# Hybrid decoder block on 8 cores: row sums on TensorE, blocks turned by DMA, joined scores, own Sigmoid and Silu, new orders

## The chip, the cores and the metric

One Trainium2 chip, all 8 NeuronCores, one launch. Each core works on its own 512 of the 4096 rows; no core waits for another. The time is that of the slowest core, in device microseconds (us). A core has TensorE (PE, with its weight loads as PEld), VectorE (DVE), ScalarE (ACT), GpSimd (POOL) and SyncE (SP), which here only issues DMAs. The engines run their lists in order and meet at semaphores.

## The reference, cut to what matters

```python
h = rms_norm(x, g_in)
qa, ka, va, za, qb, kb, vb, zb, a_lr, gate_a, gate_b = split(h @ w_in)      # D_IN = 4880 columns
# branch A: sliding-window attention, 8 query heads, 2 key heads, window 128, learned sinks
oa = sliding_window_gqa_sinks(rope(qa), rope(ka), va, sinks) * silu(za)
# branch B: gated linear attention, 4 heads, 64 x 128 state, chunks of 64
log_a = log_sigmoid(a_lr @ w_alpha_up + b_alpha) / 16
ob = gla_chunked(qb, kb, vb, log_a)          # the state runs over ALL earlier rows
ob = ob * rsqrt(mean(ob * ob) + eps) * g_gla_norm * silu(zb)
merged = sigmoid(gate_a) * (oa @ w_out_a) + sigmoid(gate_b) * (ob @ w_out_b)
out = rms_norm(x + merged @ w_o, g_final)
```

## The kernel before

A core owns 4 blocks of 128 rows and also reads the 28 blocks before them, since it builds the state of branch B at its first row by itself: 32 blocks of 128 x 1024 in all. Products run in fp16 with three passes (high x high, high x low, low x high), so each operand is split into a high and a low half: ScalarE writes the high half (`s`: x16[..][:, 0]), VectorE the low one (L1013). In such a product a block is the stationary side and must stand with its columns on the partitions: it is "turned", by TensorE (`t`, L856, 16 transposes of 128x128 a block into two PSUM banks) and copied out by ScalarE (L803) and VectorE (L1020).

Weights come in 14 chunks of 1024 rows and 512 columns (2 MB; the first, `wkey`, has 272). A chunk's way: SP loads it into `stage`; ScalarE squares it with a running sum (L506, `wq`); VectorE adds the 8 sums of a row (L512); GpSimd adds over the 128 partitions with PARTITION_ALL_REDUCE (L516, `chunk_over_rows`); VectorE makes a power-of-two scale of it (L446 to L523); then the split `wh`: high rows by ScalarE (even ones, L530) and VectorE (odd ones, L533), low rows by VectorE (L541), but rows 1 and 5 by GpSimd (`POOL_LO`, L550 and L553). Every product of the chunk waits until all 8 rows are split.

First phase (to 434 us): for each of the 28 earlier blocks, a chain with one PSUM bank (KEYS): `k` (24 matmuls of 272 columns) -> copies `kev` -> `ar`, `a` (a small transpose) -> `z` -> softplus `zx` -> `l` (GpSimd halves, L752 and L754) -> `c` (running decay sums, L908 and L913, and `ek`, L833) -> GpSimd `kw` (L761 to L766) -> `m` (12 matmuls of 512 columns, L922), which adds the block to a sum in banks 4 to 7. `k` of the next block waits for `zs` of this one, since both use bank KEYS. Between these stand `u` (24 matmuls of 512 columns, L559): 5 chunks times the 4 own blocks. Silu of the 1024 gate columns is composed of clamp, Exp, Ln, maximum, Exp and a product over DVE, ACT and POOL.

Second phase (434 us to the end): four chunks of gates `g` (C_GA0 to C_GB1, 4 blocks each), each turned into a sigmoid by a composed way (`gc` copy, `gm` clamp on POOL L1299, `gx` Exp and Ln on ACT L1384 and L1386, `gl` maximum on DVE L1719, `gs` Exp on ACT L1391), and for each own block b: `T` turns q, k and the GLA parts, `S` the attention scores (L1565 on 128 rows for the high half of the keys, L1566 on 64 rows for the low half, 32 matmuls of 128 columns), `Z` forget logits, `P` turned probabilities, `V` values, `GS`, `KT`, `GO`, `INC` the linear attention. Then `to` (turned branch outputs, L1497), `y` (two output projections), `tm` and `f` (last projection), and the final norm.

What each engine does in which order is written out by hand in lists of step names (`FIRST_ORDER`, `ORDER`); the ring of PSUM banks 0 and 1 follows a planned order (`Slots`).

Of the kernel before, what the change touches and what calls it, by code (L numbers as in the profile page):

```python
# [19 lines left out]
ALU = mybir.AluOpType  # L20
# [7 lines left out]
RADD = bass.bass_isa.ReduceOp.add  # L28

NCORES = 8  # L30
P = 128
# [32 lines left out]
POOL_LO = (1, 5)  # L64
PASSES = ((0, 0), (0, 1), (1, 0))
XR, X16R = 6, 5
# [20 lines left out]


def first_order():

    chunks = (C_KVQ, C_ZA, C_ZB, C_QA, C_VB)

    place = {(c, t): 3 + (NB * i + t) * (NPRE - 1) // (NB * len(chunks)) for i, c in enumerate(chunks)
             for t in range(NB)}
    at = {}
    for f, c in [(place[c, 0], c) for c in chunks] + [(NPRE, C_GA0)]:
        for o, step in ((-4, ("wq", c, 0)), (-4, ("wq", c, 1)), (-3, ("ws", c)), (-3, ("wh", c, 0)),
                        (-2, ("wh", c, 1)), (-2, ("wh", c, 2)), (-1, ("wh", c, 3)), (-1, ("wl", c + 1))):  # L100
            at.setdefault(f + o, []).append(step)
        for t in range(NB):
            if c < C_GA0:
                at.setdefault(place[c, t], []).append(("u", c, t))
    at.setdefault(3 + NB, []).append(("uh", 0, 0))
    for t in range(NB):
        for o, step in ((0, 0), (1, 1), (2, 2), (2, 3)):
            at.setdefault(15 + 4 * t + o, []).insert(0, ("silu", t, step))
    for i in range(5):
        at.setdefault(5 + i, []).append(("ang", i))  # L110
    for t in range(-1, NB):
        at.setdefault(14 if t < 0 else 21 + t, []).append(("rope", t))
    order = [("xl", 0), ("wl", C_KB)] + [("xl", n) for n in range(1, XR)]
    order += [("x", 0), ("wq", C_KB, 0), ("r0", 0), ("r1", 0), ("wq", C_KB, 1), ("r2", 0), ("ws", C_KB), ("x", 1),
              ("r0", 1), ("r1", 1), ("s", 0), ("wh", C_KB, 0), ("wh", C_KB, 1), ("t", 0), ("r2", 1), ("s", 1),
              ("x", 2), ("r0", 2), ("r1", 2), ("te", 0), ("wh", C_KB, 2), ("t", 1), ("wh", C_KB, 3), ("r2", 2),
              ("x", 3), ("r0", 3), ("r1", 3), ("wl", C_KVQ), ("x", 4)]
    for n in range(NX + 2):
        j = n - NB
        late = [i for i in at.get(j, []) if i[0] in ("u", "uh")]  # L120
        early = [i for i in at.get(j, []) if i not in late]
# [1891 lines left out]
```

## Time and profile before

| | |
|---|---|
| time before, median of 2 runs | 774.06 us (773.31 to 774.8) |
| the profiled execution | 763.43 us; its slowest core, 4, spans 761.7 us |
| spans of the cores | 748.4 to 761.7 us |
| busy on core 4: PE, PEld, DVE, ACT, POOL | 635.6 (83%), 356.5, 463.2 (61%), 419.2 (55%), 272.3 us (36%) |
| chain that ended last | PE 31%, DVE 5%, ACT 2%, POOL 2% |
| DMA | 50.65 MB, the main queue 18.7% of 16 engines' span |

A busy PE is not PE at its peak, since the ends of matmuls are modelled and the clock granted to it changes. So the profile is read by what PE waits for, and by how far apart equal matmuls start.

### The profile page before, as it was taken

How to read it: one execution, taken by the hardware profiler on the slowest of the kernel's cores; microseconds unless marked ns; L12 is line 12 of the kernel's file. 1: busy time of each engine (PE TensorE's matmuls, PEld its weight loads, DVE VectorE, ACT ScalarE, POOL GpSimd, SP SyncE). 2: the span in 40 equal slices, each digit the busy share in tenths (PEclk: the TensorE clock that was granted, in tenths of full speed). 3: DMA queues.
4: the chain of work that ended last, by engine and by line, in shares of the span. 5: the costliest groups of instructions: out<-in, count | busy, mean ns of one | idle time of the engine just before them, and what ended most of it. 6: DMA issues, size and time to landing. Idle time of an engine off the chain costs nothing. (4 is left out here: it accounts for less than half of the span.)

```text
span 761.7 us, 11029 instructions; the slowest of 8 cores (748.4 to 761.7 us)
## 1 busy us (share of the span) xinstructions
PE 635.6 (83%) x3769; PEld 356.5 (47%) x3769; DVE 463.2 (61%) x1125; ACT 419.2 (55%) x980; POOL 272.3 (36%) x327
## 2 busy tenths in 40 slices
PE   0675894999789969969878999999889887799796
PEld 0554551656456545536435464454544544344342
DVE  1745734774275456437656348677768879687534
ACT  4975573357347654654642355865568668245403
POOL 2102522514162135236655414233152431732431
PEclk9997997999999989989988988787877878788777
DMA  7531310051032001400302001103020021304002
GB/s 225 156 123 57 139 57 28 1 193 57 1 133 89 29 29 33 162 0 1 111 1 111 0 2 60 52 0 112 1 111 1 1 111 57 138 1 166 0 1 110
DMA packets 10979, 50.65 MB, mean 66 GB/s; under 512 B 1990, under 2 KB 2092, under 8 KB 7596
## 3 DMA queue, kind: packets, MB, share of 16 engines
q1 hardware_dynamic: 10924, 49.95, 18.7%
q8 instruction: 30, 0.49, 0.3%
q14 instruction: 25, 0.20, 0.1%
HBM read 47.81 MB, written 2.10 MB: 66 GB/s over the span
## 5 line engine op out<-in xcount | busy, mean ns | idle before, releaser
L559 PE MATMUL bank<-wbuf,hTo 128*128 128x512 f16 x1152 | 294.2, 421 | 10.3 <-POOL wbuf L553 5.6
L559 PEld LDWEIGHTS bank<-wbuf,hTo 128*128 128x128 f16 x1152 | 121.4, 106 | 169.8 <-issue 102.0
L559 PE MATMUL bank<-wkey,hTr 128*128 128x272 f16 x648 | 85.6, 292 | 1.4 <-DVE zs L1048 1.4
L922 PE MATMUL bank<-x,kw 128*128 128x512 f16 x336 | 81.8, 397 | 5.3 <-POOL kw L766 5.3
L559 PEld LDWEIGHTS bank<-wkey,hTr 128*128 128x128 f16 x648 | 65.4, 103 | 17.6 <-issue 2.9
L541 DVE SCALAR_TENSOR_TENSOR wbuf<-stage,wgi,wbuf 128x512 f16<-128x512 f32 x72 | 65.7, 940 | 8.7 <-ACT wbuf L530 3.9
L550 POOL TENSOR_SCALAR stage<-stage,wgi 128x512 f32<-128x512 f32 (+1 forms) x28 | 51.1, 1826 | 31.7 <-DVE wbuf L533 23.9
L856 PE MATMUL bank<-ident,x 128*128 128x128 f16 x512 | 38.3, 232 | 26.5 <-DVE x L1013 23.3
L922 PEld LDWEIGHTS bank<-x,kw 128*128 128x128 f16 x336 | 33.7, 102 | 43.8 <-issue 6.2
L516 POOL PARTITION_ALL_REDUCE wall<-wsum x14 | 5.6, 402 | 134.6 <-DVE wsum L512 91.9
L1013 DVE SCALAR_TENSOR_TENSOR x<-xin,rstd,x 128x1024 f16<-128x1024 f32 x32 | 41.8, 1310 | 12.7 <-ACT x L795 12.6
L761 POOL TENSOR_TENSOR kw<-kpre,ek 128x256 f32<-128x256 f32 x28 | 22.0, 785 | 74.9 <-ACT ek L833 60.4
L803 ACT ACTIVATE hTr<-bank 128x1024 f16<-128x1024 f16 x27 | 27.4, 1016 | 37.7 <-PE bank L856 37.6
L856 PEld LDWEIGHTS bank<-ident,x 128*128 128x128 f16 x512 | 33.9, 104 | 29.6 <-issue 23.0
L506 ACT ACTIVATE wbuf<-stage,gain_in 128x512 f16<-128x512 f32 x64 | 45.2, 709 | 2.2 <-DMA stage<-w_chunks 2.2
L795 ACT ACTIVATE x<-xin,rstd 128x1024 f16<-128x1024 f32 x32 | 36.3, 1143 | 16.1 <-PE bank L922 8.9
L530 ACT ACTIVATE wbuf<-stage,wgi 128x512 f16<-128x512 f32 x48 | 32.1, 711 | 23.2 <-DVE wgi L523 22.8
L752 POOL CAST la<-la 128x256 f16<-128x256 f32 x28 | 17.0, 608 | 64.7 <-DVE la L1055 64.7
L913 PE MATMUL bank<-la,triN 128*128 128x256 f16 x56 | 11.8, 296 | 32.8 <-POOL la L754 32.8
L833 ACT ACTIVATE ek<-bank 128x256 f32<-128x256 f32 x28 | 10.6, 378 | 48.9 <-PE bank L913 48.9
L1048 DVE TENSOR_SCALAR zs<-bank 128x256 f32<-128x256 f32 x28 | 11.8, 423 | 40.4 <-PE bank L898 40.4
L785 ACT ACTIVATE junk<-xin 128x1024 f16<-128x1024 f32 x32 | 33.6, 1049 | 3.6 <-DMA xin<-x_blocks 3.3
(308 smaller groups left out, 1142.8 us busy)
## 6 DMA issues: line engine op xcount, KB each, us to landing
stage<-w_chunks SPq DMA_DIRECT2D x26, 1024.0 KB, 7.9
xin<-x_blocks SPq DMA_DIRECT2D x32, 512.0 KB, 6.2
sg<-x_own SPq DMA_DIRECT2D x4, 512.0 KB, 4.8
out<-o SPq DMA_DIRECT2D x4, 512.0 KB, 2.6
stage<-w_keys SPq DMA_DIRECT2D x2, 544.0 KB, 5.4
brn<-g_final SPq DMA_DIRECT2D x1, 512.0 KB, 10.4
up<-kw SPq DMA_DIRECT2D x3, 8.5 KB
up<-up SPq DMA_DIRECT2D x2, 8.5 KB
```

The costliest lines, as they stand in the source:

```text
L506: last = act.activation(dump[k], raw(c)[:, k, :], ACT.Square, scale=gains(c)[:, k:k + 1], accum_out=wsq[:, c, k:k + 1])
L530: eng.activation(w[:, 0, k, :], raw(c)[:, k, :], ACT.Copy, scale=wgi[:, c, k:k + 1]).then_inc(s_whi[0], 1)
L541: last = dve.scalar_tensor_tensor(w[:, 1, k, :], raw(c)[:, k, :], wgi[:, c, k:k + 1], w[:, 0, k, :], ALU.mult, ALU.subtract)
L550: pool.tensor_scalar(raw(c)[:, k, :], raw(c)[:, k, :], wgi[:, c, k:k + 1], None, ALU.mult).then_inc(s_wps, 1)
L559: last = pe.matmul(o, lhs[:, l, k0 + k, :], rhs[:, r, k0 + k, cols], start=k == n == 0, stop=k == kn - 1 and n == 2)
L761: pool.tensor_tensor(kw[:, :], kpre[n % 3][:, :], ek[n % 2][:, :], ALU.mult).then_inc(s_kw, 1)
L785: act.activation(junk[:, :], xin[n % XR][:, :], ACT.Square, accum_out=ss[:, i]).then_inc(s_xss, 1)
L795: act.activation(x16[n % X16R][:, 0, :], xin[n % XR][:, :], ACT.Copy, scale=rstd[:, i]).then_inc(s_xhi, 1)
L803: act.activation(turned(n)[:, 0].rearrange("p k t -> p (k t)"), bank16(SLOTS1.bank(key + (0,))), ACT.Copy).then_inc(s_emp["A"], 1)
L856: last = pe.transpose(o[:, k * P:(k + 1) * P], x16[key[1] % X16R][:, part, k * P:(k + 1) * P], ident16[:, :])
L922: last = pe.matmul(bank[4 + 2 * p + half][:, :], kw16[n % 2][:, l, p * P:(p + 1) * P], xs[:, r, half * 512:(half + 1) * 512], start=n == i ...
L1013: dve.scalar_tensor_tensor(x16[n % X16R][:, 1, :], xin[n % XR][:, :], rstd[:, i], x16[n % X16R][:, 0, :], ALU.mult, ALU.subtract).then_inc ...
```

## The change

The profile's lines are those of before; names are the same.

- `chunk_over_rows` leaves GpSimd: TensorE multiplies the 128x8 sums by a matrix of ones (`wr`, 8 columns), VectorE reduces the result from PSUM. PARTITION_ALL_REDUCE is gone.
- `POOL_LO` is empty: VectorE makes all low rows.
- Blocks 5 to 31 are turned by a DMA transpose issued by SP (`dt`), from x16 straight into a ring of 4 `hTr`; TensorE still turns blocks 0 to 4. Of the branch outputs, 3 of 4 are turned by DMA too (`ot`).
- Chunk loads are cut in quarters; the first product of a chunk waits for the split row by row (`fresh`).
- Scores: the low keys fill 128 rows (zeros in the other head's half), own and previous block stand side by side, so 16 matmuls of 256 columns replace 32 of 128.
- ScalarE's own Silu and Sigmoid, batched in one step each (`ang:4`, `sg:0`, `sg:1`), with two table loads around each.
- Shorter reciprocal roots (2 or 3 DVE operations for 4), a product less in the tail, and all orders written anew.

```diff
-POOL_LO = (1, 5)
+POOL_LO = ()
-XR, X16R = 6, 5
+XR, X16R, HTR = 5, 5, 4
...
-        def chunk_sum(dve, c):
-            dve.wait_ge(s_wsq, 2 * (c + 1))
-            dve.tensor_reduce(wsum[:, c:c + 1], wsq[:, c, :], AX.X, ALU.add).then_inc(s_wsum, 1)
-
-        def chunk_over_rows(pool, c):
-            pool.wait_ge(s_wsum, c + 1)
-            pool.partition_all_reduce(wall[:, c:c + 1], wsum[:, c:c + 1], P, RADD).then_inc(s_wall, 1)
...
+        def chunk_over_rows(pe, c, place):
+
+            pe.wait_ge(s_wsq, 2 * (c + 1))
+            if c == 0:
+                pe.wait_ge(s_one_col, 1)
+            return pe.matmul(place[:, 0:KT], gain_one[:, 0:1].broadcast_to([P, P]), wsq[:, c, :], start=True,
+                             stop=True)
...
+                    elif kind == "dt":
+                        sp.wait_ge(s_xhi, n + 1)
+                        sp.wait_ge(s_xlo, n + 1)
+                        if n - HTR > NB:
+                            x_turned(sp, n - HTR)
+                            sp.wait_ge(s_kp, n - HTR - NB + 1)
+                        sp.dma_start(turned(n)[:, :, :, :].rearrange("p a k t -> p (a k) t"),
+                                     x16[n % X16R][:, :, :].rearrange("p a d -> p (a d)"),
+                                     transpose=True).then_inc(s_xT[(n - NB - 1) % HTR], 16)
...
+                        act.preload_act_table_set("silu_and_others")
...
+                        for own in range(NB):
+                            for c in (C_ZA, C_ZB):
+                                emptied(act, ("u", c, own))
+                            act.activation(proj[own][:, ZAC:NA], proj[own][:, ZAC:NA], ACT.Silu).then_inc(s_sl, 1)
                         act.preload_act_table_set("natural_log_exp_and_others")
...
-                        for g in range(KVH):
-                            rows = slice(g * HD, (g + 1) * HD)
-                            for bk, v in (((4, 6)[g], n % 2), ((5, 7)[g], 1 - n % 2)):
-                                for j in range(GRP):
-                                    o = bank[bk][:, j * P:(j + 1) * P]
-                                    pe.matmul(o, qs[:, g, j, :], ks[v][:, g, :], start=True, stop=False)
-                                    last = pe.matmul(o, qs[rows, g, j, :], kl[v][rows, :], start=False, stop=True)
-                                last.then_inc(s_sc, 1)
+                        for hd in range(HEADS):
+                            g, j = divmod(hd, GRP)
+                            o = bank[4 + hd // 2][:, hd % 2 * 2 * P:(hd % 2 + 1) * 2 * P]
+                            pe.matmul(o, qs[:, g, j, :], both_hi[:, g].rearrange("p v t -> p (v t)"), start=True,
+                                      stop=False)
+                            last = pe.matmul(o, qs[:, g, j, :], both_lo[:, g].rearrange("p v t -> p (v t)"),
+                                             start=False, stop=True)
+                            if hd % 2:
                                 last.then_inc(s_sc, 1)
...
+                    elif kind == "sg":
+
+                        for c in SIDES[n]:
+                            for u in range(NB):
+                                emptied2(act, ("g", c, u))
+                        act.preload_act_table_set("sigmoid_and_others")
+                        for a in range(2):
+                            gates = sg0[:, :, a, :] if n == 0 else proj[a][:, 0:NB * 512]
+                            act.activation(gates, gates, ACT.Sigmoid).then_inc(s_sg, 1)
+                        act.preload_act_table_set("natural_log_exp_and_others")
```

TensorE in the middle of the first phase. Before, a step of one earlier block (`t` is the row with `ident,x`, `k` the one with `wkey`, `m` the one with `kw`):

```order
165 L856 MATMUL bank<-ident,x_1 128x128 x16
166 L559 MATMUL bank<-wkey,hTr 128x272 x24
167 L908 MATMUL bank<-la_0,triT 128x256 x2
168 L913 MATMUL bank<-la_1,triN 128x256 x2
169 L559 MATMUL bank<-wbuf,hTo 128x512 x24
170 L891 MATMUL bank<-ident_b,a 102x128
171 L922 MATMUL bank<-x_3,kw_1 128x512 x12
```

And now, where all of chunks 1 to 4 are done and nine blocks stand without any `u`:

```order
142 L442 MATMUL bank<-wkey,hTr 128x272 x24
143 L806 MATMUL bank<-x_1,kw_1 128x512 x12
144 L775 MATMUL bank<-ident_b,a 102x128
145 L782 MATMUL bank<-up,aTp 128x256
146 L792 MATMUL bank<-la_1,triT 128x256 x2
147 L797 MATMUL bank<-la_0,triN 128x256 x2
148 L442 MATMUL bank<-wkey,hTr 128x272 x24
```

The 16 transposes are gone from the list, and the `u` of a block stands earlier in the phase, so only `m` is left between one `k` and the next.

SP in the same stretch, now (before it has only loads there, an `xin` for each block and two halves for each chunk):

```order
60 L586 DMA_TRANSPOSE hTr<-x_3 128x16x128
61 L586 DMA_TRANSPOSE hTr<-x_4 128x16x128
62 L592 DMA xin<-x_blocks 128x1024
63 L586 DMA_TRANSPOSE hTr<-x_0 128x16x128
64 L592 DMA xin<-x_blocks 128x1024
65 L586 DMA_TRANSPOSE hTr<-x_1 128x16x128
66 L380 DMA stage<-w_chunks 128x1024 x2
67 L586 DMA_TRANSPOSE hTr<-x_2 128x16x128
```

Each turn stands between a load of a later block and pieces of the next chunk, and each waits on SP for the low half of its block.

TensorE at the scores `S` of the second own block, before:

```order
582 L1551 MATMUL bank2<-aT,wal 128x128 x2
583 L1565 MATMUL bank4<-ks0,qs 128x128
584 L1566 MATMUL bank4<-kl0,qs 128x128
585 L1565 MATMUL bank4<-ks0,qs 128x128
586 L1566 MATMUL bank4<-kl0,qs 128x128
```

And now:

```order
587 L1426 MATMUL bank2<-aT,wal 128x128 x2
588 L1438 MATMUL bank4<-ks,qs 128x256
589 L1440 MATMUL bank4<-kl,qs 128x256
590 L1438 MATMUL bank4<-ks,qs 128x256
591 L1440 MATMUL bank4<-kl,qs 128x256
592 L1438 MATMUL bank5<-ks,qs 128x256
```

A head now takes two matmuls of 256 columns on full 128 rows, where it took four of 128, half of them on 64 rows.

## Rows read from the trace of the kernel before

**Rows 1.** Spans and granted TensorE clock of the cores.
```profile
core 4: 761.7 us, clock 0.870
die 0 (median of its cores): 751.3 us, clock 0.904
```
**Rows 2.** Windows: length, busy of PE, PEld, DVE, ACT, POOL, clock, DMA share.
```profile
22.00:50.00 28.00, 21.26 (x172) 16.37 (x173) 16.40 (x45) 23.61 (x50) 3.68 (x4) 0.94 0.53 153
50.00:434.00 384.00, 322.77 (x2116) 193.59 (x2114) 212.13 (x537) 201.63 (x452) 153.72 (x208) 0.93 0.18 64
434.00:500.00 66.00, 64.05 (x314) 32.96 (x314) 42.01 (x102) 42.85 (x102) 19.48 (x20) 0.81 0.09 33
500.00:640.00 140.00, 125.72 (x674) 66.50 (x672) 113.68 (x259) 96.60 (x253) 47.60 (x37) 0.77 0.13 50
640.00:762.00 122.00, 101.84 (x499) 47.10 (x498) 73.38 (x160) 43.14 (x95) 44.01 (x32) 0.79 0.19 69
```
**Rows 3.** Timeline around one row sum: start, length, what; last idle before and releaser.
```profile
116.10 0.40 POOL L516 PARTITION_ALL_REDUCE wall<-wsum  x1 [5.89 <-issue]
127.27 0.66 POOL L754 TENSOR_TENSOR la<-la,la 128x256 f16<-128x256 f32 x1 [7.97 <-issue]
127.99 0.61 PE L913 MATMUL bank<-la,triN 128*128 128x256 f16 x2 [7.69 <-POOL la L754]
```
**Rows 4.** Groups of the page: count, busy, mean ns, idle before and releaser.
```profile
L559 PE MATMUL bank<-wbuf,hTo 128*128 128x512 f16 x1152 | 294.2, 421 | 10.3 <-POOL wbuf L553 5.6
L922 PE MATMUL bank<-x,kw 128*128 128x512 f16 x336 | 81.8, 397 | 5.3 <-POOL kw L766 5.3
L856 PE MATMUL bank<-ident,x 128*128 128x128 f16 x512 | 38.3, 232 | 26.5 <-DVE x L1013 23.3
L541 DVE SCALAR_TENSOR_TENSOR wbuf<-stage,wgi,wbuf 128x512 f16<-128x512 f32 x72 | 65.7, 940 | 8.7 <-ACT wbuf L530 3.9
L516 POOL PARTITION_ALL_REDUCE wall<-wsum x14 | 5.6, 402 | 134.6 <-DVE wsum L512 91.9
```
**Rows 5.** Waits: engine and line, for whom, us in total, times, longest.
```profile
PE bank L913 <- POOL la L754: 32.8, 6, 7.7
```
**Rows 6.** Timeline of PE: `k` after a row sum's stall, two later ones, second-phase stall.
```profile
68.18 5.25 PE L559 MATMUL bank<-wkey,hTr 128*128 128x272 f16 x24 [0.61 <-DVE zs L1048]
...
132.37 2.94 PE L559 MATMUL bank<-wkey,hTr 128*128 128x272 f16 x24
...
140.47 2.94 PE L559 MATMUL bank<-wkey,hTr 128*128 128x272 f16 x24
...
554.82 2.07 PE L1624 MATMUL bank<-proj,k 128*128 128x256 f32 x4 [5.05 <-ACT k L1453]
```
**Rows 7.** Timeline of PE at the scores of own block 0, and the gates behind.
```profile
471.04 0.24 PE L1565 MATMUL bank<-ks,qs 128*128 128x128 f16 x1
...
476.50 0.29 PE L1566 MATMUL bank<-kl,qs 64*128 64x128 f16 x1
476.72 7.65 PE L559 MATMUL bank<-wbuf,hTo 128*128 128x512 f16 x25
...
519.57 14.28 PE L559 MATMUL bank<-wbuf,hTo 128*128 128x512 f16 x48
```
**Rows 8.** Timeline at the start: POOL's first row sum, PE's first products.
```profile
16.82 0.40 POOL L516 PARTITION_ALL_REDUCE wall<-wsum  x1 [12.21 <-issue]
...
28.89 4.44 PE L559 MATMUL bank<-wkey,hTo 128*128 128x272 f16 x24 [2.15 <-DVE wkey L541]
```
**Rows 9.** DMA issues of the page (KB each, us to landing), and the main queue.
```profile
xin<-x_blocks SPq DMA_DIRECT2D x32, 512.0 KB, 6.2
out<-o SPq DMA_DIRECT2D x4, 512.0 KB, 2.6
```
**Rows 10.** DMA queue in all, and in the first 3.5 us: packets, MB, share.
```profile
q1 hardware_dynamic: 10924, 49.95, 18.7%
...
q1 hardware_dynamic: 190, 0.08, 22.2%
```
**Rows 11.** Groups of DVE: the maximum of the composed sigmoid.
```profile
L1719 DVE TENSOR_TENSOR gtmp<-proj,gtmp 128x512 f32<-128x512 f32 x8 | 6.3, 803 | 0.0
```

More of the change, by code:

```diff
@@ L27 @@
 U32 = mybir.dt.uint32
-RADD = bass.bass_isa.ReduceOp.add
 NCORES = 8
@@ L315 @@
+ORDER = {e: [(s.split(":")[0], *map(int, s.split(":")[1].split(","))) for s in o.split()] for e, o in ORDER.items()}
+OUT_BY_DMA = 3
 TAIL_RING = [4, 5, 6, 7, 2, 0, 1, 3]
-TAIL_START = SECOND[SECOND.index(("tail", 0)) + [_o[0] for _o in SECOND[SECOND.index(("tail", 0)):]].index("y")]
+TAIL_START = ("y", 1, 0)
 SLOTS2 = Slots([0, 1])
-for _o in SECOND:
+for _o in ORDER["TENSOR"]:
+    if _o == TAIL_START:
+        SLOTS2.use(TAIL_RING)
     if _o[0] == "g":
@@ L321 @@
     elif _o[0] in ("to", "tm"):
[L322 to L324 removed]
+        SLOTS2.take(_o + (0,), "A")
+        SLOTS2.take(_o + (1,), "D")
     elif _o[0] == "y":
@@ L607, in hybrid_block @@
             s_xlo = sem("x_lo")
+            s_xT = [sem(f"x_turned_{i}") for i in range(HTR)]
             s_fill = sem("ring_filled")
@@ L651, in turned, with x_turned @@
             def turned(n):
-                return hTo[n] if n < NB else hT_halo if n == NB else hTr[n % 2]
+                return hTo[n] if n < NB else hT_halo if n == NB else hTr[(n - NB - 1) % HTR]
+            def x_turned(eng, n):
+                if n <= NB:
+                    for part in range(2):
+                        emptied(eng, ("t", n, part))
+                else:
+                    i = n - NB - 1
+                    eng.wait_ge(s_xT[i % HTR], 16 * (i // HTR + 1))
             def weights(c):
@@ L851, in _ @@
             def _(pe):
-                def turn_parts(key, part):
-                    fill_wait(pe, key + (part,))
-                    o = bank16(SLOTS1.bank(key + (part,)))
-                    for k in range(KT):
-                        last = pe.transpose(o[:, k * P:(k + 1) * P], x16[key[1] % X16R][:, part, k * P:(k + 1) * P],
-                                            ident16[:, :])
-                    last.then_inc(s_fill, 1)
-                pe.wait_ge(s_msk, 2)
                 for key in FIRST_ORDER["TENSOR"]:
@@ L881, in _ @@
                     elif kind == "k":
-                        for part in range(2):
-                            emptied(pe, ("t", n + NB, part))
+                        x_turned(pe, n + NB)
                         need(pe, s_zs, n)
@@ L1223, in hybrid_block @@
             s_gf = sem("g_final_loaded")
+            s_oT = [sem(f"out_turned_{t}") for t in range(OUT_BY_DMA)]
             s_ys = sem("branch_scales")
@@ L1645, in _ @@
                             pe.wait_ge(s_og, NB)
-                        for part in range(2):
-                            emptied2(pe, ("to", u, part))
-                        split_done(pe, C_OUT0 + n)
+                        if u < OUT_BY_DMA:
+                            pe.wait_ge(s_oT[u], 16)
+                        else:
+                            for part in range(2):
+                                emptied2(pe, ("to", u, part))
+                        if u > 0:
+                            split_done(pe, C_OUT0 + n)
                         for a in range(2):
```

695 lines of the change are left out of this document (268 added, 427 removed).

## The prediction

> **What bounds the kernel now.** I read the stages first [rows 2]. From 50 to 434 us PE is busy 322.8 of 384 us at a granted clock of 0.93, from 434 on 291.6 of 328 us at 0.77 to 0.81. No other engine comes near that, except DVE between 500 and 640 us (113.7 of 140). So PE's list sets the end: what leaves it, or what it no longer waits for, comes off the time. The clock has two faces. In the first phase the full 2.4 GHz is granted but for what follows a stall; in the second core 4 mostly has 0.81, while the other die as a whole has 0.904 over the span against 0.870 here [rows 1]. That costs core 4 about 10 us against the other die.
>
> What PE waits for is next. The reader should see in [rows 3] a stall that no busy time shows: GpSimd idles 5.9 us ahead of PARTITION_ALL_REDUCE with nothing to wait for ("issue"), and 8.0 us more in the first plain instruction after it. Fourteen row sums have 134.6 us of idle ahead of them [rows 4]; behind nearly each stands such a gap of 7 to 8 us. GpSimd also halves `la` for `c` and `kw` for `m`, so PE stands still: 32.8 us at L913 [rows 5] and 5.3 us at L922 [rows 4] in the first phase; in the second 5.05 us [rows 6] and, at a chunk whose low rows GpSimd makes, 5.6 us [rows 4].
>
> **The change, part by part.** All terms are for core 4 of the profiled execution, span 761.7 us.
>
> Row sums on TensorE. The matmul of 8 columns is nearly free for PE, and the reduce on DVE replaces one that was there. Gone: 32.8 + 5.3 = 38.1 us of waits in the first phase; a few tenths of each stay as an ordinary chain latency, so I take -37. After each stall the clock stands at half: `k` takes 5.25 us after one and 2.94 otherwise [rows 6], 2.3 us in `k` alone and near 3 with what follows, six times: -18. Second phase: 5.05 + 5.6, so -10.5. What could take the stall's place is PE itself waiting for ScalarE's squares in `wr`; ScalarE is busy 201.6 of 384 us and loses the copies, so I add only +2 for it.
>
> Turned by DMA, PE's side. 512 transposes are 38.3 us busy [rows 4]; 432 of them go: 32.3 us by the share, of which the modelled ends overlap; a part only filled waits that now show. I take -27. The 48 for three branch outputs: 48 x 38.3/512 = -3.5.
>
> The turn itself is in no row. Below: `out`, 512 KB in one piece, lands 2.6 us after its issue [rows 9]. Above: a turned block is written in runs of 128 fp16, 256 bytes, so 2048 of them; the small transfers of the start take 22.2% of 16 engines' 3.5 us for 190 packets [rows 10], 65 ns each, and 2048 x 65 ns / 16 = 8.3 us. Being written in short runs it is nearer to the upper row; I take 6 us. 50 MB of loads take 0.187 x 761.7 = 142 us [rows 10], some 91 us for the first phase's 32 MB. 27 x 6 + 91 = 253 us fit into the 373 us that the phase has below, and a block is ready two blocks ahead of its `k`. So it is hidden, but for +3 where a turn stands behind chunk pieces. At 8.3 us a block needs 8.3 + 1.5 us of DMA against 7.75 us of work in nine blocks: +18.
>
> The Trainium skill speaks against this edit: its page "VectorE: DVE Perf Modes", section "The three transpose paths", has 1309 ns for a 128x128 turned by DMA and 390 ns by TensorE. If its 16 squares went one after another, a block would take 21 us, an estimate from that page. TensorE's 16 take about 1.2 us here [rows 4], far less than the page's 390 ns each, so single figures don't add up there, and I expect the same for DMA.
>
> New order of the first phase. `k` to `k` took 8.1 us at full clock with a turn and `m` in between [rows 6]. Without a turn I put the pure block at 7.75 us: `k` 2.85, `m` 2.65, four small products 1.2, and about 1.1 of waits for `ar`, the copy of `a` and `zs`. Its work is 6.4 us, and nine blocks have no `u`: +12. Silu in one step holds ScalarE for two loads and four wide operations ahead of a `c`: +4, though it takes work from three engines that hid it. At the end of the phase the chain of block 27 stands bare but for `m`: +4.
>
> Start. The first product begins at 28.9 us, the first row sum ended at 17.2 after 12.2 us in which GpSimd did nothing [rows 8]. DVE's split of the key chunk (8 low rows) follows the sum directly now, and the product starts with the first rows, but the stretch to 50 us is also ScalarE's (23.6 of 28 us, [rows 2]), which loses little there. -8 of the 11 that lie between.
>
> Scores. 32 matmuls take 471.04 to 476.72, 5.7 us [rows 7]. The new 16 have the columns of half a 512-column matmul each; such a one starts every 0.26 us at 0.81 (6.3 us for 24), so 16 x 0.13 = 2.1 us. Four blocks: 4 x 3.6 = -14.5. The clock falls to half in the scores' second part, and the gates behind pay: 14.28 us for 48 where 12.6 is usual [rows 7]. -5.5 for four places.
>
> Low rows on DVE: 14 in the second phase at 0.94 us [rows 4] = 13 us; the maximum of 16 gates goes, 0.8 us each [rows 11] = 13 us. DVE stays at its 229 us while the phase shrinks. Between 500 and 640 us 113.7 us of DVE work would stand in about 119 us, so DVE's chain shows: +8. The two Sigmoid steps block ScalarE for some us each, but `y` stands there for PE: 0. Roots and tail: -1.
>
> Sum: -37 - 18 - 10.5 - 27 - 3.5 - 8 - 14.5 - 5.5 - 1 = -125; +2 + 3 + 12 + 4 + 4 + 8 = +33. Net -92: first phase 434 to some 371, second 328 to about 299, span 670 us, execution 671.5 with the 1.7 us around it. The median before (774.06) is 1.4% above its profiled execution (763.43); I keep that ratio: 681.
>
> **Rivals.**
>
> A, the turn is slow. SP's transposes become the bound of the first phase when 27 T + 91 + 22 us of start pass 371, so from T = 9.6 us; all 92 us are gone at T = 13. At T = 14 the phase takes 491 us and the kernel 802. For it: short runs, one queue, and chunk loads behind each turn. Against: the upper row gives 8.3. By the skill's figure for the single square, 21 us, it would be near 1000; that sentence hangs on the page alone.
>
> B, DVE, ScalarE and the chain of a block bound it. With PE's fillers gone, each wait shows: 2 us more in each of 28 blocks loses 56 us at most; with half of that, and half of the second phase's gain lost to DVE (92%+ busy in the middle), about +40: 720. For it: DVE's share [rows 2]; against: DVE and ACT are at 55% and 53% in the first phase and lose work.
>
> C, the clock. Core 4 has 0.81 in the second phase already; if a denser first phase brought 0.81 there, 290 us of its PE work would take 68 more, of which idle time swallows a third: +45, 725. Against: PE's share of its phase would be 290/371, no denser than now.
>
> D, the edits on GpSimd do nothing, since its gaps belong to loading code whatever runs: 37 + 18 + 10.5 stay, 747. Each gap stands at a row sum, so this is unlikely.
>
> **Chances and range.** The forecast, 648 to 708 around 681: 0.60. B 0.17, C 0.08, D 0.03 (all faster). A 0.08: half of it within 2% or better, half slower. A mixture of small misses that leaves 2% or less: 0.04. About 2% is what a measurement here can tell from no change. Faster 0.89, same 0.05, slower 0.06. The range leaves out A and D, and a gain beyond 648: 648 to 735.
>
> **What would show it.** No PE wait on GpSimd above 2 us, and GpSimd without gaps; the turn's landing time between 3 and 9 us, and no PE wait at a `k` for a DMA; `k` to `k` near 7.75 us in the middle of the first phase; `S` about 2.1 us a block with the clock staying up behind it; DVE over 90% busy in the own blocks. The forecast is wrong if turns land after more than 10 us, if PE's idle time outside the start stays above 90 us, or if 0.81 shows in the first phase.

## The result and the profile after

The changed kernel takes 605.04 us (median of 11 runs, 596.95 to 662.4), the one before 775.62 (10 runs, 760.9 to 781.09). The ratio is 0.786, interval 0.776 to 0.796: faster, by far more than 2%, and the slowest run of the changed kernel (662.4) is still below the fastest of the one before (760.9). The forecast was 681 with a range of 648 to 735, so the time lies 43 us below the range. In many executions some pairs of cores show a granted clock of 0.81 for a long stretch and end later, so below I give, beside medians, the span of the fastest core of a run: 744 to 749 us before, 588 to 591 after, in nearly every execution.

The cores of the profiled execution (604.45 us):

```profile
core 3: 589.7 us, clock 0.990
core 4: 602.4 us, clock 0.963
...
die 0 (median of its cores): 592.3 us, clock 0.986
```

Before, core 4 had 0.870 and die 0 had 0.904 [rows 1]. Windows of core 4 after, columns as in [rows 2]:

```profile
50.00:334.00 284.00, 275.37 (x1657) 158.22 (x1656) 160.21 (x406) 168.80 (x417) 107.66 (x178) 1.00 0.59 137
334.00:400.00 66.00, 62.01 (x405) 37.37 (x404) 48.20 (x127) 43.95 (x116) 2.39 (x4) 0.97 0.10 33
400.00:500.00 100.00, 88.68 (x557) 49.38 (x556) 93.02 (x218) 77.82 (x202) 16.06 (x14) 0.93 0.34 85
500.00:602.00 102.00, 88.48 (x419) 40.14 (x416) 66.61 (x145) 41.40 (x94) 15.04 (x11) 0.87 0.26 83
```

The first phase ends at 334 us instead of 434, and from 50 us on PE is busy 275 of 284 us at a clock of 1.00; before it was 323 of 384 at 0.93. The second takes 268 us instead of 328. There DVE is busy 93 us of the 100 between 400 and 500.

What PE waited for in the first phase, behind its first 30 us, is the row that says most. The waits view, of before and then of after (us in total, times, longest):

```profile
PE bank L913 <- POOL la L754: 32.8, 6, 7.7
PE bank L891 <- DVE a L1038: 16.7, 10, 3.1
...
PE bank L898 <- DVE aTp L1043: 2.4, 7, 0.5
```

```profile
PE bank L782 <- DVE aTp L927: 4.0, 11, 0.7
PE bank L442 <- DVE zs L932: 3.7, 14, 0.6
PE bank L442 <- DVE wbuf L422: 2.6, 4, 1.3
PE bank L442 <- ACT hTo L691: 2.2, 2, 1.4
```

All such waits add up to 64.7 us before and to 13.7 after. Not only the stall on GpSimd is gone: so is the 16.7 us at `a`, which the forecast had left alone. A block without `u` and with one `m` now takes 6.8 us from `k` to `k`:

```profile
216.54 2.94 PE L442 MATMUL bank<-wkey,hTr 128*128 128x272 f16 x24 [0.17 <-DVE zs L932]
219.32 2.75 PE L806 MATMUL bank<-x,kw 128*128 128x512 f16 x12
221.91 0.22 PE L775 MATMUL bank<-ident_b,a 128*102 128x128 bf16 x1
222.44 0.28 PE L782 MATMUL bank<-up,aTp 102*128 102x256 bf16 x1 [0.32 <-DVE aTp L927]
...
223.34 2.94 PE L442 MATMUL bank<-wkey,hTr 128*128 128x272 f16 x24 [0.17 <-DVE zs L932]
```

`m` stands between `k` and `a`, where PE would wait for DVE's parts of `a`. What is left between `k` and `k` is 6.3 us of work and two waits, 0.32 and 0.17 us.

The turn, from the page's DMA issues and queues of after (KB each, us to landing; packets, MB, share of 16 engines), beside [rows 9, 10]:

```profile
q1 hardware_dynamic: 77356, 65.69, 43.3%
...
hTr<-x SPq DMA_TRANSPOSE x27, 5.6
```

The groups of TensorE after, where they answer to [rows 4] and [rows 7]:

```profile
L442 PE MATMUL bank<-wbuf,hTo 128*128 128x512 f16 x1152 | 265.1, 390 | 8.6 <-DMA hTo<-o 3.8 <-DVE wbuf L422 2.6 <-issue 1.9
...
L1438 PE MATMUL bank<-ks,qs 128*128 128x256 f16 x32 | 7.2, 273 | 1.3 <-DVE qs L1628 1.3
...
L395 PE MATMUL bank<-wsq,gain_one 128*128 128x8 f32 x28 | 4.9, 248 | 8.1 <-ACT work L386 3.5 <-ACT wbuf L386 2.1 <-ACT sg L1213 1.2
```

### The profile page after: what moved, and what is told of

It is laid out like the page before. It is cut to its first block and busy times, and to the rows that moved or that the text cites. A ratio compares the mean times of both kernels' runs of the same rounds, so it can differ in the third digit from the quotient of the medians.

```text
span 602.4 us, 9646 instructions; the slowest of 8 cores (589.7 to 602.4 us)
## 1 busy us (share of the span) xinstructions
PE 542.9 (90%) x3253; PEld 305.4 (51%) x3253; DVE 405.0 (67%) x1011; ACT 369.1 (61%) x910; POOL 144.6 (24%) x231
## 3 DMA queue, kind: packets, MB, share of 16 engines
q1 hardware_dynamic: 77356, 65.69, 43.3%
## 5 line engine op out<-in xcount | busy, mean ns | idle before, releaser
L442 PE MATMUL bank<-wbuf,hTo 128*128 128x512 f16 x1152 | 265.1, 390 | 8.6 <-DMA hTo<-o 3.8
L442 PEld LDWEIGHTS bank<-wbuf,hTo 128*128 128x128 f16 x1152 | 113.8, 100 | 147.8 <-issue 28.9
L442 PE MATMUL bank<-wkey,hTr 128*128 128x272 f16 x648 | 79.4, 279 | 3.7 <-DVE zs L932 3.7
L806 PEld LDWEIGHTS bank<-x,kw 128*128 128x128 f16 x336 | 32.5, 98 | 34.9 <-POOL kw L657 0.7
L1193 POOL TENSOR_TENSOR brn<-brn,proj 128x1024 f32<-128x1024 f32 x4 | 9.6, 2388 | 79.4 <-DVE brn L1747 79.4
L442 PE MATMUL bank<-work,hTo 128*128 128x512 f16 x96 | 25.7, 436 | 1.4 <-ACT hTo L1346 1.4
L917 DVE TENSOR_TENSOR alr<-alr,a 128x16 f32<-128x16 f32 x28 | 9.4, 336 | 25.9 <-ACT kpre L711 25.7
L414 DVE TENSOR_SCALAR wbuf<-stage,wgi 128x512 f16<-128x512 f32 x48 | 25.8, 536 | 0.3
L939 DVE SCALAR_TENSOR_TENSOR la<-spn,zs 128x256 f32<-128x256 f32 x28 | 12.4, 443 | 19.6 <-ACT spn L717 19.6
L927 DVE COPY aTp<-bank 102x128 bf16<-102x128 bf16 x28 | 6.3, 224 | 28.5 <-PE bank L775 28.4
L715 ACT ACTIVATE spn<-spn 128x256 f32<-128x256 f32 x28 | 11.6, 413 | 21.4 <-DVE spn L934 21.4
L721 ACT ACTIVATE ek<-bank 128x256 f32<-128x256 f32 x28 | 10.5, 375 | 21.9 <-PE bank L797 21.9
```

Of the source, the lines that this page charges most:

```text
L414: eng.tensor_scalar(w[:, 0, k, :], raw(c)[:, k, :], wgi[:, c, k:k + 1], None, ALU.mult).then_inc(s_whi[1], 1)
L442: last = pe.matmul(o, lhs[:, l, k0 + k, :], rhs[:, r, k0 + k, cols], start=k == n == 0, stop=k == kn - 1 and n == 2)
L806: last = pe.matmul(bank[4 + 2 * p + half][:, :], kw16[n % 2][:, l, p * P:(p + 1) * P], xs[:, r, half * 512:(half + 1) * 512], start=n == i ...
L939: dve.scalar_tensor_tensor(la[n % 2][:, :], spn[:, :], -1.0, zs[:, :], ALU.mult, ALU.min).then_inc(s_la, 1)
```

## The experiments

Sixteen edited kernels ran, and the changed one once more as a partner for the last of them. This table gathers them; "end of phase 1" is the start of the last `m` on the fastest core of the profiled execution, "phase 2" the rest of its span (for the row sums undone, whose fastest core had 0.81 in it, that of core 6, which had none there). A kernel of the first group is the one before with parts of the change, of the second the changed one with parts undone. Two or three us between rows are not to be read: rows whose edit leaves a phase alone differ by as much in it.

```text
                                      median  fastest core  end of phase 1  phase 2
before                                758-778   744-749         430          318
+ row sums of chunks 0-6 on PE        751.0  704-706 (one 754)  386          318
+ turn by DMA                         779.0     765-767         448          319
+ both                                755.7     730-735         415          320
+ first products row by row           759.9     742-749         427          318
+ dummies in the stalls               753.0     738-742         423          316
changed                               605.0     588-591         330          259
- row sums on GpSimd again            694.5     661-689         391          270
- same, result unread                 671.4     627-644         368          260
- turned by TensorE again             757.4     708-712         450          261
- old orders in the first phase       680.0     664-669         406          261
- products wait for the whole chunk   642.7     629-634         356          276
- two low rows on GpSimd again        622.5     607-612         339          269
- scores of 128 columns, low 64 rows  621.9     606-610         331          274
- scores of 128 columns, 128 rows     606.1     591-599         333          261
- 14 DVE operations less in phase 2   598.2     583-585         330          253
- 14 DVE operations more in phase 2   611.7     597-606         331   275 (0.81)
- two waits moved                     605.0     590-600         330          260
```

### One part undone in the changed kernel: the row sums

GpSimd reduces over the partitions again, DVE adds and scales as before.

```diff
-        chunk_scale(dve, n, bank[SLOTS1.bank(k)], ...)      # after the matmul wr
+        chunk_sum(dve, n)
+        pool.partition_all_reduce(wall[:, c:c + 1], wsum[:, c:c + 1], P, RADD)   # ws:c in GpSimd's list
+        chunk_scale_pool(dve, n)
```

> The changed kernel with the row sums of all 14 chunks on GpSimd again (PARTITION_ALL_REDUCE, the sum and the scale on DVE), everything else as changed. Theory 1, the row sums' stalls and the half clock behind them were the main cost: it gives back at least what the prediction priced them at, 37 + 18 + 10.5 and part of the start's 8, so 670 to 690 us, gaps of 7 to 8 us on GpSimd are back, PE waits for them at the decay products, and the mean granted clock of an undisturbed die falls from 0.987 to about 0.93. Theory 2, most of the gain is PE work that left (turns, scores) and waits that the new orders hide: 615 to 635 us, clock still above 0.97.

And the same 14 instructions on GpSimd with a result that nobody reads:

> The changed kernel, its row sums on TensorE as they are, and beside them 14 PARTITION_ALL_REDUCE on GpSimd at the same places in its list as in the run before this one, whose results nobody reads. It tells the stall of GpSimd's own list from DVE's wait for the sum. If GpSimd's list is what matters (it halves the log decays for PE), this costs nearly as much as the whole undo: 650 to 680 us. If DVE's wait for the sum matters, it costs under 10 us: 605 to 615.

Measured: 694.5 and 671.4 us. On the fastest core 661, 72 us more than the changed kernel, and 627, 38 more. The forecast priced the row sums at 37 + 18 + 10.5 and a part of the start's 8, together up to 73: the whole agrees, its split does not. About half is GpSimd's own list standing still (all of it in the first phase: 368 against 330, the second unchanged at 260). The rest is the difference of the two runs (391 against 368, and 270 against 260 in the second phase), and DVE's wait for the sum fits it. None of it is the start: with the row sum on GpSimd the first product still begins at 18.4 us on core 0, against 18.2 on core 4 of the changed kernel. The waits of core 0 in the run with unread results show what GpSimd alone does:

```profile
PE bank L805 <- POOL la L653: 17.7, 3, 7.6
PE bank L814 <- POOL kw L665: 10.8, 2, 9.7
```

With the sums read from GpSimd, PE's waits for GpSimd are nearly as long on core 0 (25.9 us), and two rows are new there, a wait of PE and one of DVE in the first phase:

```profile
PE bank L798 <- DVE a L944: 13.7, 2, 9.9
...
DVE wpow L319 <- POOL wall L410: 33.2, 6, 10.6
```

### The same part alone in the kernel before

> The kernel before with one part of the change alone: the row sums of chunks 0 to 6 on TensorE (its slots of the ring laid out anew for them), the other 7 still on GpSimd. By the prediction's prices, 37 of waits, 18 of clock and about 8 at the start: 63 less than before, 710 to 715 us. Theory 1 (the clock behind the stalls was priced too low): under 700 us and the clock of the undisturbed die from 0.904 to above 0.93. Theory 2 (another wait takes their place in the old order): 735 to 760.

Measured: 704 to 706 us on the fastest core in five of six runs, 43 less than before, all in the first phase; the median, 751, is that of runs in which one pair of cores or more had 0.81. The profiled execution, which had none in its first 600 us, ended at 719. So this part gives 44 us in the phase where its price was 63, and neither theory came. The 38 us of waits for GpSimd went, but for 1.4; PE waits 5.8 us for ScalarE's squares at the new `wr` instead, where the forecast had 2; the first product begins 3 us earlier (25.1 against 27.7); and the half clock is worth less than 18, as a run below shows.

### The turn, alone and undone

> The changed kernel with blocks 5 to 31 turned by TensorE again (432 transposes, their copies out on ScalarE and DVE, no DMA transposes in the first phase; one block ahead as before). By the prediction's price, 27 us of PE work: 630 to 640 us. Rival, the transposes only fill what PE would wait for: 608 to 615. Rival the other way, the 54 copies out put the chain of a block on ScalarE and DVE in PE's way and PE's waits bring the half clock: above 650 us, clock under 0.96.

> The kernel before with one part alone: blocks 5 to 31 turned by DMA into 4 buffers, no transposes and no copies out for them; row sums, scores and orders as before (the transposes issued in SyncE's list between the loads; 5 input buffers instead of 6). By the prediction's price, 27 us of PE work less: about 750 us against 778 of the kernel before on this chip, undisturbed cores about 725 us against 750. Theory 3 (raised by the undo, which cost 121 us on undisturbed cores): the turn's copies and ring places stand in the chain of a block, so taking them out gives more than PE's 27 us: undisturbed cores under 705 us. Rival: in the old order the stalls of GpSimd bound the block and the turn only filled them: above 740 us.

> The kernel before with both: row sums of chunks 0 to 6 on TensorE and blocks 5 to 31 turned by DMA. Undisturbed cores of the kernel with the rows alone took 705 to 711 us, 44 less than before. If the two parts only add: 44 plus what the turn alone gives (25 by the prediction). Theory 4: they are worth more together, since PE's list is dense only when both kinds of waits are gone, and then no half clock is left: under 650 us and a clock above 0.97 in the first phase. Rival: the new orders were what made it dense; then 670 to 685.

```diff
-    t:n in TensorE's list, te:n on ScalarE and DVE, for n > 4
+    sp.dma_start(turned(n)..., x16[n % X16R]..., transpose=True)      # dt:n, and back for n_turn
```

Here the measured values lie on both sides of the forecast's 27 us. Undone in the changed kernel, the turn costs 120 us on the fastest core. Put alone into the kernel before, it makes it slower: 779.0 us against 758.0 in the same session, ratio 1.027 (1.024 to 1.029). With the row sums beside it, 730 to 735 us, 28 more than the row sums alone. The waits of the kernel before with the turn alone, behind its first 30 us and in the first phase, show why:

```profile
PE bank L926 <- POOL la L768: 31.0, 6, 7.4
PE bank L904 <- DVE a L1051: 20.3, 11, 6.1
PE bank L555 <- DVE zs L1061: 11.7, 18, 1.9
PE bank L555 <- DMA hTr<-x: 10.0, 2, 8.2
...
PE bank L911 <- DVE aTp L1056: 7.3, 6, 5.4
```

PE's waits grew from 64.7 to 97.2 us, and its busy time fell by 14 us only (325 against 339), since the granted clock from 30 us on is 0.89 for 0.93: together the 18 us. The transposes had stood between `z` and the next `k`, and between `k` and `a`, where the chain of a block passes through DVE and ScalarE: they were what PE did meanwhile. `zs` went from 1.4 us in 3 waits to 11.7 in 18. Waits for turns, the longest issued right behind both 1 MB halves of a chunk, added 10.0. In the other direction, PE waits behind its first 30 us 10.5 us for the split rows `x`, 17.6 for a ring bank and 38.5 for the copies out, 54 operations on the two engines of the chain. Each turn stood right behind a `k` there, one block ahead; so 120 is the price of that placing, and no run tells how small it gets with orders written around the turns.

### The orders

> The changed kernel with the first phase's five orders of the kernel before (less the steps that are gone, and with the places of the row sums and DMA turns of the run that put both into the kernel before). Second phase as changed. That run's first phase ended at 415 to 425 us, the changed kernel's ends at 331. If the new orders are what makes the first phase dense, most of those 84 us come back: first phase over 400 us, undisturbed cores 660 to 675. Rival, the code does it (512 KB load pieces, products that start on a chunk's first rows, own Silu, fewer steps on GpSimd): first phase under 360, undisturbed cores under 620.

```diff
 FIRST_ORDER = {   # all five lists: those of before, less gm/silu/wh/ws on GpSimd; with wr and dt placed
-    "TENSOR": ... u:4,3 z:14 c:13 k:15 m:12 a:15 z:15 c:14 k:16 m:13 a:16 c:15 z:16 m:14 k:17 ...
+    "TENSOR": ... k:16 u:3,2 a:16 m:14 c:15 z:16 k:17 u:3,3 a:17 c:16 z:17 m:15 k:18 m:16 a:18 ...
```

Measured: 680.0 us, 76 more than the changed kernel on the fastest core, all in the first phase (406 against 330). Its waits there, behind the first 30 us, add up to 70.7 us against 13.7, and the rest is clock: 0.94 granted against 1.00 on the fastest cores:

```profile
PE bank L776 <- DVE a L923: 21.8, 9, 5.3
PE bank L443 <- DMA hTr<-x: 10.0, 1, 10.0
PE bank L396 <- ACT wbuf L387: 9.6, 3, 4.5
PE bank L443 <- DVE zs L933: 8.1, 15, 0.6
PE bank L783 <- DVE aTp L928: 7.1, 6, 4.9
```

The code of the first phase with the old orders ends at 406, where the kernel before with rows and turn ended at 415. So of the 100 us that the phase lost, the parts that remove work or a stall bring 24 in the old orders, and the orders that were written for them 76. Some 20 us of the waits stand at steps that the old orders never had, `wr` (9.6) and the blocks turned by DMA (10.0). They were put into the old lists by hand, so a part of the 76 may be their placing. The new orders without the removed work were not run as a whole; with the turns back, or the row sums back, they lose 120 and 61 us of this phase.

### Products that start on a chunk's first rows

> The changed kernel with every product waiting for its whole chunk's split instead of its own two rows. The start gained 10.7 us (first product at 18.2 us, was 28.9), of which the prediction took 8 for row sum and first rows together. If the row-by-row wait carries part of it: 3 to 6 us worse at the start, and 1 us at each of 13 chunks where DVE is late: undisturbed cores 595 to 605. Rival: nothing, since each chunk's split is ahead of its first product: 590 to 593.

> The kernel before with one part alone: the first product of each chunk waits row pair by row pair instead of for the whole split. In the changed kernel, taking this part out cost 40 to 45 us (first phase 354 against 331, second 280 against 260). If it is worth that in any order: undisturbed cores 705 to 712 against 750. If only orders that bring the split just in time need it: within 8 us of before, 742 to 750, most of it at the start.

```diff
-                if fresh is not None:
-                    chunk_ready(pe, fresh, k0 + k)       # two rows at a time, for block 0 of a chunk
+                split_done(pe, n)                        # and the other way round in b_fresh
```

Taken out of the changed kernel it costs 42 us on the fastest core (26 in the first phase and 17 in the second in the profiled execution), far past the 595 to 605 us that I expected. Only the start came as expected: the first product begins at 22.2 us, 4.3 later than in the changed kernel. The waits of the whole span:

```profile
PE bank L442 <- DVE wbuf L422: 33.0, 8, 7.1
...
PE bank L442 <- DVE wkey L422: 7.1, 1, 7.1
```

Put into the kernel before it gives some 3 us (first product at 25.6 against 27.7 us, first phase 427 against 430; ratio 0.994, 0.989 to 0.998), which the spans of the fastest core (742 to 749) don't tell apart from nothing. There PE waits for no split row in the first phase once the start is over. The new orders bring the split just in time, and the row-by-row wait is what they rest on.

### Low rows, scores, DVE

> The changed kernel with two of the eight low rows of each chunk on GpSimd again (rows 1 and 5, two steps each). The prediction put 8 us on DVE's chain in the own blocks, and 5.6 us on one wait for such a row before. If DVE bounds the own blocks (90 to 96% busy), this takes load off it and gains there: second phase under 255 us against 260. If GpSimd's two slow steps per row are what is waited for: 5 to 20 us worse, first phase above 335.

> The changed kernel with the scores in 128-column matmuls again, the low part on 64 rows as before. By the prediction's prices 14.5 for the matmuls and 5.5 for the clock behind them: undisturbed cores 610 us against 590 to 595, median about 625. Rival: the clock does not fall, since nothing else stalls: 604 for an undisturbed core.

> The changed kernel with the scores in 128-column matmuls, the low part on all 128 rows. The run with 64 rows took 606 to 621 us by core, 17 to 20 more than the changed kernel on an undisturbed one. If the switch between 128 and 64 rows made the matmuls slow (0.17 us apart before), this one is near the changed kernel: 592 to 597 for the fastest core. If it is their number (64 instead of 32 passes over the array a block), it is near the other: 600 to 606.

> The changed kernel without the low rows 0 and 4 of the seven chunks of the second phase: 14 operations of DVE of 0.94 us, 13 us, left out, so the gates and outputs lack these rows' low parts; nothing takes their place. If DVE's list bounds the own blocks, 6 to 12 us less (582 for an undisturbed core against 590 to 595). If PE bounds and DVE only shares: 0 to 3 us less.

> The changed kernel with 14 more operations on DVE at the same places, a maximum over 128x512 into one unused column each (some 0.55 us by the maxima of the same width in the profile, 8 us together). If DVE bounds the own blocks: 5 to 8 us more. If not: 0 to 2.

```diff
+POOL_LO = (1, 5)                                                              # two low rows on GpSimd
+pe.matmul(o, qs[rows, g, j, :], both_lo[rows, g, v, :], start=False, stop=True)  # 64 rows; or qs[:, ...]
+if c < C_GB0 or k not in (0, 4):                                              # 14 operations less
+dve.tensor_reduce(spare, raw(c)[:, k, :], AX.X, ALU.max)                      # 14 more
```

Two low rows on GpSimd cost 18 us, about half in either phase, although they take load off DVE: GpSimd needs two steps for a row (1.95 and 1.20 us) that DVE does in one of 0.79, and PE waited 7.9 us in five places for such rows. The scores are worth 17 us on the fastest core (20 had been forecast), and 12 of them are the switch between 128 and 64 rows, since with 128 rows the same number of matmuls costs only 4 to 5. At the scores of the second own block the switching matmuls start 0.16 us apart, and 0.22 once the granted clock has fallen to 0.50 among them; on 128 rows they start 0.055 us apart at 1.00, so that a block's 32 take 1.8 us, as the changed kernel's 16 do. So the fall of the clock that the forecast priced is real too, and it belongs to the switch:

```profile
L1440 PE MATMUL bank<-ks,qs 128*128 128x128 f16 x64 | 15.9, 249 | 1.2 <-DVE qs L1628 1.2
L1441 PE MATMUL bank<-kl,qs 64*128 64x128 f16 x64 | 15.9, 248 | 0.0
```

```profile
L1440 PE MATMUL bank<-ks,qs 128*128 128x128 f16 x64 | 7.6, 219 | 1.2 <-DVE qs L1628 1.2
L1441 PE MATMUL bank<-kl,qs 128*128 128x128 f16 x64 | 7.6, 219 | 0.0
```

The first pair of rows is the run with 64 rows, the second that with 128. DVE's list: the operations left out last 0.79 us each in the changed kernel (11 us in all) and give 6 us; the 14 more last 0.68 us each (9.5 us) and cost 7 us, by the medians (611.7 against 605.0) and by the one run with a pair of cores free of 0.81 (597 against 590). So more than half of a change in DVE's list shows in the time: it is what mostly bounds the own blocks. PE has a share, since pairs of cores whose PE runs at 0.81 from some 440 to 530 us on end about 12 us later.

### The clock behind a stall

> The kernel before with 348 matmuls of 256 columns whose result nobody reads, put ahead of the six places of the first phase at which PE stands still for GpSimd (5 to 7.7 us each), as long as the stall and no longer: the waits stay, but PE never stands still there. If the half clock behind a stall is what a stall costs on top (18 us by the prediction), undisturbed cores lose 10 to 20 us of their 750: 730 to 740. If it costs more than that, because a stall also opens the long stretches at 0.81, the median falls by more than 20. If neither, 750 and 778 stay, or get some us worse.

```diff
+        for _ in range(count):       # 52 to 72, at c:0, 4, 15, 19, 24 and m:9
+            pe.matmul(bank[RUN][:, 2 * P:4 * P], triT16[:, :], wkey[:, 0, 0, 0:2 * P], start=True, stop=True)
```

The dummies write into the unused half of the bank in which the decays are summed, and with their start flag they change these sums; no wait or length depends on the values. By the Trainium skill, page "PSUM — Partial Sum Buffer", section "The four PSUM rules", a matmul that starts a group clears the accumulation bits of its whole bank; the run is in line with it, its output differing from the reference's by 0.11 in relative error. Measured: 738 to 742 us on the fastest core, 7 less than before; ratio 0.994 (0.992 to 0.996). GpSimd's stalls are as long as they were (24.0 us of "issue" at the row sums of the phase, 24.6 before); PE fills them, and what stands behind runs at full clock. Behind the stall of [rows 3], before and with the dummies:

```profile
128.60 3.93 PE L922 MATMUL bank<-x,kw 128*128 128x512 f16 x12
```

```profile
118.50 9.69 PE L854 MATMUL bank<-wkey,triT 128*128 128x256 f16 x72
...
128.36 2.75 PE L931 MATMUL bank<-x,kw 128*128 128x512 f16 x12
130.95 2.94 PE L559 MATMUL bank<-wkey,hTr 128*128 128x272 f16 x24
```

It is `m` that gets shorter here, 2.75 for 3.93 us; `k` behind it took 2.94 before as well (at 132.37 in [rows 6]). The `k` of 5.25 us stands behind another stall and takes 2.94 with the dummies. Added up over the six places, the matmuls behind the stalls took 14 us longer before than the same ones at full clock, not the 18 that I had put from one of them, and taking that away gives 7. So half clock is real and half of it shows; that PE would have spent the other half waiting for the chain is my reading, no run shows it. (The dummies of the place shown end 2 us after GpSimd is ready, so 7 is a lower bound.)

### Two more waits taken away

> The changed kernel with two steps moved: the DMA turn of output 1 is issued ahead of the load of chunk 11, which waits for chunk 10's split (PE stood still 3.8 us for it and ran the next 24 products in 8.3 us instead of 5.3), and the row sum of chunk 12 behind the turns of output 3 (PE waited 3.5 us for the squares). If waits cost what they show plus the half clock behind, 6.8 + 3.5: 7 to 10 us less than the changed kernel, 582 for an undisturbed core. If the time only moves to the next wait: 0 to 3 us less.

> The changed kernel itself, unchanged, as the partner of the next run on the same chip: 590 to 603 us by core, as in the first comparison.

```diff
-        wl:10,3 wl:11,0 ot:1 wl:11,1          and    y:1,2 wr:12 to:3 tm:0
+        wl:10,3 ot:1 wl:11,0 wl:11,1          and    y:1,2 to:3 wr:12 tm:0
```

Measured: 605.02 against 605.13 us, no change. The wait for the DMA (3.80 us in the first comparison, 3.5 on the fastest core of the partner) is gone, and in its place stand 3.3 us for DVE:

```profile
PE bank L442 <- DVE gtmp L1781: 3.3, 1, 3.3
```

That fits a stretch bound by DVE: a wait taken off one semaphore shows up at the next. None of the runs beats the changed kernel with its whole work done.

## Why the prediction was wrong

The sign was right; the size was not, and neither were the two parts that the first phase hangs on, the order and the turn: 681 was forecast, 605.0 measured. Of these 76 us, 37 are the first phase of core 4 (371 forecast, 334 measured), 31 the second (299 and 268; by the forecast's own terms the phases come to 369 and 301), and 9 the ratio of 1.4% between median and profiled execution, which the changed kernel does not have (605.04 and 604.45).

- **Step that failed: "New order of the first phase ... +12", with +3, +2 and +4 + 4 for new waits.** I priced the pure block at 7.75 us from the waits of the old order, and read the new order as a source of waits only. It takes 76 us off the phase. The block takes 6.8: of the 1.35 us above its work that I took for fixed, 0.5 are left (and my items, 2.85 + 2.65 + 1.2, give 6.7 of work where I wrote 6.4). None of the other charges showed in the first phase's waits, and the 16.7 us at `a` that the sum left standing went too. The charge of 2 for `wr` was due in the second phase instead, where PE waits 6.8 us there.
- **"Turned by DMA, PE's side ... -27": wrong, and by the order also in its sign.** Alone it is +18 in the phase, in the new orders -120. My own clause "a part only filled waits that now show" named the mechanism; I gave it and the overlap of the modelled ends 5 us. The turn itself came as forecast: 5.6 us to landing (6 forecast), some 3.9 us of 16 engines each (43.3% of 602 us less the 142 us of loads, over 30 turns), no `k` waiting for it. Rival A didn't come.
- **Row by row: counted only at the start, inside -8.** It is worth 42 us in these orders, and the largest single term that the sum lacks.
- **Row sums on TensorE: right in size by luck.** 73 forecast, 72 measured for the undo: 61 in the first phase, 11 in the second (10.5 forecast). But -18 for the clock was too much (14 in the rows of before, 7 by the dummies), nothing of it is the start, and DVE's wait for the sum, which stands in no term, makes up for both: 23 in the first phase. In the orders from which I took the prices the same part gives 44 of 63.
- **Scores: right in size**, 20 forecast, 17 measured; the reason was half right, since the row switch is 12 of it. `S` takes 1.8 us a block.
- **Start: right in size**, first product at 18.2 us against 28.9 [rows 8], 8 forecast, 10.7 measured. Of the reasons given, the first rows bring 4.3 (the run that waits for the whole chunk), the row sum nothing in the new orders and 3 in the old; the other 6 no run takes apart.
- **DVE's chain, +8: right in kind.** DVE is 93% busy in 400 to 500, and the two runs give its slope. Its low rows, which I counted as load, gain 18 us net, 10 of them in the second phase, since GpSimd's way was slower.
- **Rival B** (the chain's waits show once the fillers are gone) describes the kernel before with the turn alone, at 1.2 us a block (32.5 over 28) for its 2, and not the changed one. **Rival C** did not come in the profiled executions: with PE busy 97% of 284 us, the clock was 1.00 on all eight cores. But in 2 of 18 executions of the changed kernel (662.4 and 663.2 us) one pair had a mean of 0.85 to 0.86 and took about 660 us; a pair that gets 0.81 only in the second phase takes 603, so there it most likely began in the first.

Not tried: own Sigmoid and Silu, the loads in quarters, the shorter roots, and the second phase's orders apart from the two steps moved. Of the 31 us by which the second phase beat the forecast, row by row (17, in no term) and the low rows (10, which the sum charged instead) are the candidates that were measured; the rest stays open. The second phase lost 59 us on the fastest core. The undone parts give 15 (scores), 11 (row sums), 17 (row by row) and 10 (low rows), 53 in all, if they don't overlap; no run here tells that.

## What to carry to other kernels

Taking work off the bounding engine gains nothing where that work filled a chain's waits, until the order gives the engine something else to do there (here +18 us, and -120 in orders written without it). So price "remove" and "reorder" together, from the sum of waits in the stretch (64.7 us here) and not from the busy time removed, and ask of each new order which waits of the old one it fills. A finer wait (row by row) cost nothing where it wasn't needed, and decides how late its producer may come.

## What had not been expected of the hardware

Long stretches at a granted clock of 0.81 set in behind stalls in the traces. In the run with unread reductions all cores stall near 60 us. These are windows of core 0 and, behind them, of core 3 (columns as in [rows 2]):

```profile
60.00:80.00 20.00, 11.46 (x66) 6.97 (x65) 4.46 (x15) 8.42 (x24) 3.51 (x6) 0.74 0.49 127
80.00:100.00 20.00, 17.93 (x104) 9.72 (x102) 14.11 (x35) 12.52 (x30) 5.29 (x7) 1.00 0.54 132
120.00:260.00 140.00, 132.51 (x768) 74.94 (x767) 67.86 (x176) 73.91 (x185) 40.81 (x63) 0.98 0.48 117
```

```profile
60.00:80.00 20.00, 10.51 (x55) 5.78 (x53) 3.74 (x11) 7.88 (x24) 3.52 (x6) 0.73 0.53 128
80.00:100.00 20.00, 20.00 (x104) 11.14 (x105) 14.23 (x39) 11.93 (x30) 5.13 (x7) 0.81 0.55 118
120.00:260.00 140.00, 139.52 (x665) 71.58 (x664) 59.58 (x154) 64.74 (x166) 30.32 (x46) 0.81 0.42 98
```

Both resume at 0.50 and rise to 1.00 some us later; core 0 goes on there, core 3 falls to 0.81 at 79 us and keeps it for 180 us, has it again from 500 us on, and ends 39 us later (667.3 against 628.3). Neighbours (0 and 1, 2 and 3, 4 and 5, 6 and 7) nearly always share it, and which pairs are hit changes from run to run. In the profiled executions of the changed kernel no core had it before 440 us, though all eight were dense from 50 us on; behind the waits between 440 and 530 us it set in for some pairs, which end some 12 us later. The Trainium skill, page "TensorE: Matmul & The Clock Gate", part "The HAM clock gate", describes a current limit of 13/16 of the clock for a whole die under dense matmuls on three cores. The level agrees, 0.81; here it came by pairs of cores, and in the profiled executions not in 284 us of dense work on all of them, but behind a stall. That a stall brings it on is what these traces suggest; no run isolates it, and the two executions near 660 us have no trace. The reduction's stall itself came back in the changed kernel with the row sums on GpSimd. In the first phase of core 0 five of seven reductions have 5.8 to 7.4 us of "issue" ahead of them (the first two stand behind longer waits for DVE), and GpSimd idles 6.9 us or more again before its next step. Two of them on core 2:

```profile
94.08 0.40 POOL L410 PARTITION_ALL_REDUCE wall<-wsum  x1 [8.36 <-issue]
...
148.21 0.40 POOL L410 PARTITION_ALL_REDUCE wall<-wsum  x1 [5.74 <-issue]
157.68 0.98 POOL L675 TENSOR_TENSOR kw<-kpre,ek 128x256 f32<-128x256 f32 x1 [9.08 <-ACT ek L744]
```
